# Sample tiles of a fused input projection, dealt over four column groups of TensorE

## The chip, the core and the metric

The kernel runs on one core of one Trainium2 chip. The metric is device time in microseconds (us) of one execution; lower is better. Engines are named as the profile names them: PE is TensorE's matmul, PEld its weight load, DVE VectorE, ACT ScalarE, POOL GpSimd, SP SyncE (here it only issues DMAs).

## What is computed

One inference step of a decoder with two layers, on 256 prompt tokens and 8 sample tokens (one new token of each of 8 sequences with a past of 1024). Each layer is a SwiGLU, a token mixer and a second SwiGLU, each with a residual and a layer norm. The mixer begins with one input projection, and its columns go to three groups of heads:

```python
(aq, ak, av, bq, bck, bcv, bsk, bsv, bwk, bwv, bg, cx, cg) = jnp.split(h @ lp['w_in'], offs, axis=-1)
...
kvc_new = jnp.stack([rope(heads(bck, B_KV_HEADS), pos), heads(bcv, B_KV_HEADS)], 2)
...
yc, h_last, conv_new = rglru(cx, cg, prefix, h0, lp['conv_w'], lp['conv_b'], lp['lru_wr'], lp['lru_br'], lp['lru_wi'], lp['lru_bi'], lp['lru_lam'])
```

For the sample tokens, the caches of the past (dilated windows, 32-row blocks compressed by a weighted sum, selected 64-row blocks, a window of 512) are read from DRAM through a page table.

## The kernel before

All matmuls against large weights are done in three products of rounded halves: a weight `w` is split by ACT into `w_high` (rounded, L1161) and by DVE into `w_low` (the rest, L1447), the activations likewise into `mix_x_high` and `mix_x_low`. `product` (L714 to L719) issues `w_low·x_high`, `w_high·x_low` and `w_high·x_high` for each 128-row chunk of the contraction; there are 8 chunks (`KC`).

The order of every engine is written out by hand, with semaphores between engines. Within a layer's mixer, `mix` on PE (L738) does the projection like this:

- four feature-major tiles from the first weight slot (C group), each followed by one `compress` but the first;
- then four groups g = 0 to 3 of 512 columns, one weight slot each (`WIN_USE + 1 + g`). Each group has three token tiles t: two of 128 prompt tokens and, for t = 2, the sample tile of 8 tokens (8 stationary columns, 512 moving columns, 24 matmuls). After every tile stands one `compress` (L741): four matmuls on four groups of 32 columns of the array, which add up 32-row blocks of the cached pages; it waits for `bc_weighted`. In g = 2 and 3 two tiles of cached keys are transposed after it (`key_tiles`, L930).
- after g = 0 stand four matmuls with the LRU's gate weights (L793), after g = 2 two transposes of final states (L799, L800) and one more `compress`.

After g = 3, `keys(l, 3)` transposes the keys of the fourth cache, which must have landed.

DVE's part (L1617 on) for each tile (g, t) is, in this order: for t > 0 and g < 3 one half of the next slot's `w_low` (`split_low`, L1447, 128x2048); then `weight()` (L1593), which scales the next four pages and increments `bc_weighted`; then it waits for the tile on `v_full`, reads it from PSUM, applies the rotary embedding (L1573 to L1576) and copies (L1630, L1635, L1640, L1641). After g = 0 it waits for ACT's gates (L1650), after g = 1 it does the LRU's scan and final states (L1656 to L1670), after g = 2 `weight()` again and a copy (L1674).

ACT splits the next slot (`split_w_in`), computes the LRU's gates after g = 0 (L1249 to L1256) and its square root (L1260), and copies the transposed keys out of PSUM (`keys`, L1342).

PSUM's banks go round in pairs: `bank_v` is emptied by DVE, `bank_a` by ACT. Before PE writes a pair's bank again, it waits until the tile two places before it was read.

SP issues, in order, the pages for `compress` (`load_bc`, L437; each set of four waits until the set two before was used by PE), the weight slots (L392), and the caches (`load_cache`, L414 to L425). The set of pages for the last `compress` of the projection waits for the `compress` after tile t = 0 of g = 3, and the fourth cache's twelve DMAs stand right behind it.

Of the kernel before, what the change touches and what calls it, by code (L numbers as in the profile page):

```python
# [70 lines left out]
GATES_DONE = 2 + 4 + 4 * EARLY + 2 + 5 + 1  # L71
# [40 lines left out]
def build(nc, x_prompt, x_sample, cache_a_kv, cache_bc_kv, cache_bs_kv, cache_bw_kv, state_c_h, state_c_conv,  # L112
# [6 lines left out]
    with ctx:  # L119
# [11 lines left out]
        def sem(name):  # L131
            return ctx.enter_context(nc.semaphore(name))
# [18 lines left out]
        warm = sb("warm", [P, 1])  # L151
        pt_sb = sb("pt_sb", [1, DEC * PAGES], I32)
# [27 lines left out]
        gelu = carve(2 * TOK).rearrange("p (c t) -> p c t", c=2)  # L180

# [11 lines left out]
        finals_t = carve(256)  # L193
        vcmp = squares[:, :, :].rearrange("p c t -> p (c t)")[:, 0:512]
# [129 lines left out]
        x_restored = sem("x_restored")  # L324
        hidden_high_done, hidden_ready = sem("hidden_high_done"), sem("hidden_ready")
# [280 lines left out]
        def _(pe):  # L606
# [131 lines left out]
            def mix(l):  # L738
# [33 lines left out]

                for g in range(4):
                    k = WIN_USE + 1 + g
                    for t in range(3):
                        r, col, _ = rows_of(t)
                        out = bank_v()
                        for c in range(KC):
                            last = product(out[0:r, :], mix_x_high[:, c, col], mix_x_low[:, c, col],
                                           *parts_of(k, c, slice(0, 512)), c == 0, c == KC - 1)  # L780
                        last.then_inc(v_full, 1)
                        compress()
                        if g >= 2:
                            early = 6 * (g - 2) + 2 * t
                            key_tiles(l, early // 4, (early % 4, early % 4 + 1))
                    if g == 0:

                        pe.wait_ge(lru_w_in, 16 * 8 * (l + 1))
                        pe.wait_ge(xc_ready, l + 1)
                        for c in range(2):  # L790
                            for i in range(2):
                                out = bank_a()
                                mm(out[:, 0:TOK], lru_w[:, c * 2 + i, :], xc[:, c, :], start=True, stop=True)\  # L793
                                    .then_inc(a_full, 1)
                    if g == 2:

                        pe.wait_ge(finals_ready, l + 1)
                        out = bank_v()
                        nc.tensor.transpose(out[0:36, 0:P], finals[:, 0, :], ident)  # L799
                        nc.tensor.transpose(out[0:36, P:2 * P], finals[:, 1, :], ident).then_inc(v_full, 1)  # L800
                        compress()
# [336 lines left out]
        def _(act):  # L1138
# [95 lines left out]
            def mix(l):  # L1234
# [7 lines left out]
                for c in range(2):  # L1242
                    ps = bank_a()
                    go(gelu[:, c, :], ps[:, 0:TOK], ACT.Gelu_apprx_tanh).then_inc(a_free, 1)
                split_w_in(2)
                for c in range(2):
                    for i, dst in enumerate((lru_r, lru_i)):
                        ps = bank_a()
                        go(dst[:, c, :], ps[:, 0:TOK], ACT.Sigmoid,  # L1249
                           bias=params[:, l, 66 + 2 * i + c:67 + 2 * i + c]).then_inc(a_free, 1)  # L1250
# [6 lines left out]
                split_w_in(3)  # L1257
                act.wait_ge(lru_f, l + 1)
# [5 lines left out]
                for b in range(EARLY):  # L1264
                    keys(l, b)
# [71 lines left out]
            def keys(l, b):  # L1337

                for i in range(4) if b < EARLY else (1, 3):
# [55 lines left out]
        def _(dve):  # L1395
# [30 lines left out]
            nc.vector.memset(eps[:, :], EPS).then_inc(eps_ready, 1)  # L1426

# [170 lines left out]

# [502 lines left out]
```

## Time and profile before

| | us |
|---|---|
| median of 3 runs | 1460.26 (1459.71 to 1460.3) |
| the profiled execution | 1459.3 |
| its span, first to last instruction | 1457.5 |
| PE busy in the span | 1302.7 (89%) |
| DVE busy | 806.6 (55%) |
| ACT busy | 523.8 (36%) |
| mean granted clock of TensorE | 0.939 |

Busy time is what instructions of an engine cover. A wait is shown as idle time before an instruction, with what ended it. The chain of waits follows the work that ended last back through whatever released it. A granted clock of 1.00 is TensorE's upper level (2.4 GHz), 0.50 its lower (1.2 GHz). An fp32 matmul is one instruction in the program and two in the trace, so a `compress` of four reads x8.

### The profile page before, as it was taken

Reading aid. Unit: us, or ns where it says so; the run is one execution under the profiler, and the core shown is the slowest. Engines: PE = TensorE matmul, PEld = TensorE weight load, DVE = VectorE, ACT = ScalarE, POOL = GpSimd, SP = SyncE. Lnnn points to the kernel's source line nnn. Section 1 sums busy time; section 2 is a strip of 40 time slices with the busy share of each in tenths; the row PEclk is TensorE's granted clock in tenths of the full one; section 3 lists DMA queues with packets and bytes.
Section 4 is the critical chain, followed back from the end, with each engine's and each line's share of the span. In section 5 each row is a group of like instructions: output and inputs, shape, how many; then the busy total and the mean of one; then the engine's idle time right before and its main releaser. Section 6 shows DMA issues by size and latency. Waiting matters only on the chain.

```text
span 1457.5 us, 24721 instructions
## 1 busy us (share of the span) xinstructions
PE 1302.7 (89%) x9806; PEld 1146.9 (79%) x9806; DVE 806.6 (55%) x1531; ACT 523.8 (36%) x768; POOL 94.5 (6%) x160
## 2 busy tenths in 40 slices
PE   6999997997777989999799999799877787999994
PEld 5999996564455789999799999775545566999993
DVE  5555547765565265554565553678464644555433
ACT  3433435222343153433354333433133434343331
POOL 9000001001000010000200000100100001000001
PEclk9999998998889989999989999899987898999997
DMA  7654573756072225545635555576522522554540
GB/s 255 207 191 144 159 227 128 243 180 211 10 215 67 79 98 190 192 139 160 213 120 174 173 159 178 187 229 203 178 94 89 144 77 96 174 173 155 160 120 30
DMA packets 254823, 226.70 MB, mean 156 GB/s; under 512 B 12628, under 2 KB 234946, under 8 KB 254594
## 3 DMA queue, kind: packets, MB, share of 16 engines
q1 hardware_dynamic: 250530, 220.79, 47.6%
q0 software_dynamic: 4192, 4.53, 0.9%
q8 instruction: 68, 1.11, 0.3%
q14 instruction: 33, 0.27, 0.1%
HBM read 221.42 MB, written 3.86 MB: 155 GB/s over the span
## 4 chain that ended last, share of the span: by engine, by line
PE 80%; DVE 11%; issue 3%; SPq 2%; ACT 2%; DMA 1%; POOL 0%; DVEq 0%; ACTq 0%
PE bank L717 21%; PE bank L718 20%; PE bank L719 20%; PE bank L639 7%; PE bank L880 3%; PE bank L942 1%; PE bank L726 1%; PE bank L727 1%; SPq L405 1%; DVE bc_pages L1846 1%; PE bank L992 1%; DVE bc_pages L1863 1%; DVE rstd L1746 1%; SPq L414 1%; DVE w_low L1447 1%
## 5 line engine op out<-in xcount | busy, mean ns | idle before, releaser
L717 PE MATMUL bank<-x_high,w_low 128*128 128x264 f32 x1408 | 408.0, 290 | 26.7 <-DVE x_low L1429 22.6
L718 PE MATMUL bank<-x_low,w_high 128*128 128x264 f32 x1408 | 404.7, 287 | 0.0
L719 PE MATMUL bank<-x_high,w_high 128*128 128x264 f32 x1408 | 404.2, 287 | 0.0
L1447 DVE TENSOR_TENSOR w_low<-weights,w_high 128x2048 fp32r<-128x2048 f32 (+1 forms) x172 | 347.8, 2039 | 69.7 <-ACT w_high L1161 53.8
L717 PEld LDWEIGHTS bank<-x_high,w_low 128*128 128x128 f32 x1408 | 270.4, 192 | 30.9 <-issue 27.9
L718 PEld LDWEIGHTS bank<-x_low,w_high 128*128 128x128 f32 x1408 | 271.5, 193 | 0.0
L719 PEld LDWEIGHTS bank<-x_high,w_high 128*128 128x128 f32 x1408 | 269.9, 192 | 0.0
L717 PE MATMUL bank<-hidden_high,w_low 128*128 128x264 f32 x704 | 204.9, 291 | 0.0
L719 PE MATMUL bank<-hidden_high,w_high 128*128 128x264 f32 x704 | 200.0, 284 | 0.0
L718 PE MATMUL bank<-hidden_low,w_high 128*128 128x264 f32 x704 | 199.6, 284 | 0.0
L1203 ACT ACTIVATE w_high<-weights 128x2048 fp32r<-128x2048 f32 (+1 forms) x88 | 163.8, 1861 | 6.3 <-DMA weights<-in_ffn_wu_dram 6.1
L1533 DVE TENSOR_TENSOR shared<-shared,bank 128x264 f32<-128x264 f32 x88 | 37.8, 429 | 192.9 <-PE bank L719 192.9
L1209 ACT ACTIVATE shared<-bank 128x264 f32<-128x264 f32 x88 | 34.5, 392 | 301.1 <-PE bank L719 301.1
L1161 ACT ACTIVATE w_high<-weights 128x1408 fp32r<-128x1408 f32 (+1 forms) x84 | 125.7, 1544 | 30.0 <-DMA weights<-in_w_in_dram 30.0
L717 PEld LDWEIGHTS bank<-hidden_high,w_low 128*128 128x128 f32 x704 | 132.4, 188 | 0.9
L718 PEld LDWEIGHTS bank<-hidden_low,w_high 128*128 128x128 f32 x704 | 132.4, 188 | 0.8
L719 PEld LDWEIGHTS bank<-hidden_high,w_high 128*128 128x128 f32 x704 | 132.7, 188 | 0.0
L563 POOL TENSOR_TENSOR z<-z,mean_sb 128x264 f32<-128x264 f32 x45 | 36.6, 847 | 1129.4 <-DVE mean_sb L1483 1129.4
L1171 ACT ACTIVATE ring<-z 128x264 f32<-128x264 f32 x48 | 20.3, 424 | 248.8 <-DVE z L1481 248.8
L1481 DVE SCALAR_TENSOR_TENSOR z<-bank,x 128x264 f32<-128x264 f32 x48 | 20.8, 432 | 149.9 <-PE bank L719 106.3
L717 PE MATMUL bank<-w_high,mix_x_low 128*128 128x512 f32 (+1 forms) x192 | 77.9, 405 | 0.0
L719 PE MATMUL bank<-w_high,mix_x_high 128*128 128x512 f32 (+1 forms) x192 | 75.8, 395 | 0.0
(311 smaller groups left out, 1694.5 us busy)
## 6 DMA issues: line engine op xcount, KB each, us to landing
weights<-in_ffn_wg_dram SPq DMA_DIRECT2D x44, 1024.0 KB, 5.2
weights<-in_ffn_wu_dram SPq DMA_DIRECT2D x44, 1024.0 KB, 7.5
weights<-in_ffn_wd_dram SPq DMA_DIRECT2D x64, 704.0 KB, 5.9
weights<-in_w_in_dram SPq DMA_DIRECT2D x20, 1024.0 KB, 5.9
bc_pages<-in_cache_bc_kv_dram SPq DMA_DIRECT2D x128, 128.0 KB, 2.3
ring<-in_cache_bs_kv_dram SPq DMA_DIRECT2D x96, 128.0 KB, 2.1
ring<-in_cache_bw_kv_dram SPq DMA_DIRECT2D x12, 512.0 KB, 4.0
weights<-in_cache_bs_kv_dram SPq DMA_DIRECT2D x32, 128.0 KB, 2.4
```

What stands on the lines that cost most here:

```text
L563: nc.gpsimd.tensor_tensor(z[:, c, :], z[:, c, :], mean_sb[:, :], ALU.subtract).then_inc(sub_done, 1)
L639: return mm(*a, skip_group_check=True, **k)
L717: mm(out, w_low, v_high, start=start, stop=False)
L718: mm(out, w_high, v_low, start=False, stop=False)
L719: return mm(out, w_high, v_high, start=False, stop=stop)
L880: last = mm(out, w[:, c, (g % 4) * P:(g % 4 + 1) * P], mixed[:, c, :], start=(c == 0), stop=(c == KC - 1))
L1161: go(high(k, half), raw(k, half), ACT.Copy).then_inc(high_done, 1)
L1203: go(high(k, q), raw(k, q), ACT.Copy).then_inc(high_done, 1)
L1209: go(silu[:, q, :], banks[2 * q][:, 0:TOK], ACT.Silu).then_inc(silu_done, 1)
L1447: tt(low(k, half), raw(k, half), high(k, half).bitcast(F32), ALU.subtract).then_inc(low_done, 1)
L1481: stt(z[:, g, :], banks[4 + g % 2][:, 0:TOK], factor, x[:, g, :], ALU.mult, ALU.add).then_inc(z_done, 1)
L1533: tt(h, h, banks[2 * q + 1][:, 0:TOK], ALU.mult).then_inc(hidden_done, 1)
```

## The change

The sample tile of each group g (t = 2) is computed in another way. The operands are no longer `mix_x_high` and `mix_x_low` of 8 tokens: DVE adds both, once a layer, to `last_rows` (fp32, the last 32 tokens of each chunk, of which the last 8 are the samples). `sample_tile` deals the 8 chunks over four groups of 32 stationary columns, two chunks to a group, in plain fp32 against `w_low` and `w_high`: 16 matmuls of 32 stationary and 512 moving columns, which leave four partial rows of sums in the four quarters of a bank of `bank_a`. ACT copies that bank to SBUF (`partial`, 128x512). After `compress`, PE waits for that copy and adds the four quarters with one more fp32 matmul against `quarters`, a matrix of ones and zeros (8 stationary columns), into the same `bank_v` bank and with the same `v_full` as before. DVE makes `quarters` once at the start.

```diff
+                def sample_tile(k):
+                    out = bank_a()
+                    for half in range(2):
+                        w = [[part_of_w.bitcast(F32) for part_of_w in parts_of(k, half * 4 + i, slice(0, 512))] for i in range(4)]
+                        for n_w in (1, 0):
+                            for i in range(4):
+                                last = part(out[i * 32:i * 32 + 32, :], last_rows[:, half * 4 + i, :], w[i][n_w],
+                                            start=half == 0 and n_w == 1, stop=half == 1 and n_w == 0)
+                    last.then_inc(a_full, 1)
+                if l == 0:
+                    pe.wait_ge(quarters_ready, 1)
+                pe.wait_ge(last_rows_ready, l + 1)
                 for g in range(4):
...
-                        out = bank_v()
-                        for c in range(KC):
-                            last = product(out[0:r, :], mix_x_high[:, c, col], mix_x_low[:, c, col],
-                                           *parts_of(k, c, slice(0, 512)), c == 0, c == KC - 1)
-                        last.then_inc(v_full, 1)
+                        if t == TT:
+                            sample_tile(k)
+                        else:
+                            out = bank_v()
...
                         compress()
+                        if t == TT:
+                            pe.wait_ge(a_free, made.now(a_full))
+                            mm(bank_v()[0:DEC, :], quarters[:, :], partial, start=True, stop=True).then_inc(v_full, 1)
```

On ACT, a copy `partial_sums()` stands after `split_w_in(2)`, after `split_w_in(3)`, and twice between the key copies of g = 2 and 3:

```diff
+                def partial_sums():
+                    ps = bank_a()
+                    go(partial, ps[:, :], ACT.Copy).then_inc(a_free, 1)
                 split_w_in(2)
+                partial_sums()
...
                 split_w_in(3)
+                partial_sums()
...
-                for b in range(EARLY):
-                    keys(l, b)
+                keys(l, 0)
+                partial_sums()
+                keys(l, 1)
+                keys(l, 2, (0, 1))
+                partial_sums()
+                keys(l, 2, (2, 3))
```

On DVE, once at the start and once a layer (behind `split_low(l, WIN_USE + 1)`):

```diff
+            dve.wait_ge(consts_in, 16)
+            reduce(quarters[:, :], ident.rearrange("p (g r) -> p r g", r=32)[:, 32 - DEC:32, :], AX_X, ALU.add).then_inc(quarters_ready, 1)
...
+                dve.wait_ge(low_x_ready, (3 * l + 2) * KC)
+                tt(last_rows[:, :, :], mix_x_high[:, :, TOK - 32:TOK].bitcast(F32), mix_x_low[:, :, TOK - 32:TOK].bitcast(F32), ALU.add)\
+                    .then_inc(last_rows_ready, 1)
```

Lines after the new ones move down: L639 becomes L643 (`part`), L793 L817, L942 L966.

PE, before: the end of the sample tile of g = 0 and what follows it (L639 is `compress`, L793 the LRU's gate matmuls).

```order
L717 MATMUL bank<-w_high,mix_x_low 8x512
L718 MATMUL bank<-w_low,mix_x_high 8x512
L719 MATMUL bank<-w_high,mix_x_high 8x512
L639 MATMUL bank<-bc_pages,consts 32x256 [waits bc_weighted]
L639 MATMUL bank<-bc_pages,consts 32x256 x3
L793 MATMUL bank<-shared,lru_w 128x264 [waits a_free,xc_ready,lru_w_in]
L793 MATMUL bank<-shared,lru_w 128x264 [waits a_free] x3
```

PE, after: the same place, whole (the 16 matmuls of the sample tile, `compress`, the sum of the quarters on L806, the LRU's matmuls).

```order
L643 MATMUL bank<-w_low,shared 32x512 [waits low_done,a_free]
L643 MATMUL bank<-w_low,shared 32x512 x3
L643 MATMUL bank<-w_high,shared 32x512 x4
L643 MATMUL bank<-w_low,shared 32x512 [waits low_done]
L643 MATMUL bank<-w_low,shared 32x512 x3
L643 MATMUL bank<-w_high,shared 32x512 x4
L643 MATMUL bank<-bc_pages,consts 32x256 [waits bc_weighted]
L643 MATMUL bank<-bc_pages,consts 32x256 x3
L806 MATMUL bank<-shared,quarters 8x512 [waits v_free,a_free]
L817 MATMUL bank<-shared,lru_w 128x264 [waits a_free,xc_ready,lru_w_in]
L817 MATMUL bank<-shared,lru_w 128x264 [waits a_free] x3
```

What made the tile's `v_full` stood ahead of `compress`; it now stands behind it, and behind ACT's copy.

DVE, before and after alike (line numbers apart): the same place, from the half of `w_low` to the reading of the sample tile.

```order
L1447 TENSOR_TENSOR w_low<-weights,w_high 128x2048 [waits v_free,high_done]
L1593 TENSOR_TENSOR bc_pages<-bc_pages,cmp_w 128x1024 [waits bc_in1]
L1573 TENSOR_TENSOR shared<-bank,consts 8x512 [waits v_full]
```

Nothing moved here: `weight()` (L1593), for which `compress` waits, is still behind the half of `w_low`.

PE, after: ahead of the sample tile of g = 2 (L966 are the key transposes into the two banks of `bank_a`).

```order
L966 MATMUL bank<-consts,ring 128x128 [waits a_free,kv_in_ring0]
L966 MATMUL bank<-consts,ring 128x128 x3
L966 MATMUL bank<-consts,ring 128x128 [waits a_free]
L966 MATMUL bank<-consts,ring 128x128 x3
L643 MATMUL bank<-w_low,shared 32x512 [waits low_done,a_free]
```

The sample tile's first matmul stood on `bank_v` and now waits for `a_free`, that is for ACT's copy of the first of the two key tiles just ahead of it.

## Rows read from the trace of the kernel before

**Rows 1.** The page, part 4: the chain that ended last, by engine

```profile
PE 80%; DVE 11%; issue 3%; SPq 2%; ACT 2%; DMA 1%; POOL 0%; DVEq 0%; ACTq 0%
```

**Rows 2.** The chain of waits, 248 to 345: start us, us, what

```profile
267.42 0.66 PE bank L793 x2
...
277.03 0.64 PE bank L639 x8
...
289.71 0.41 DVE shared L1573
...
310.90 0.41 DVE shared L1573
...
313.39 1.24 DVE bc_pages L1593
...
322.42 0.33 SPq L437
...
336.61 3.92 DMA ring<-in_cache_a_kv_dram
340.58 3.30 PE bank L942 x16
```

**Rows 3.** PE's timeline, sample tile of g = 0: start, us, line, tiles

```profile
261.13 0.39 PE L717 MATMUL bank<-w_high,mix_x_low 128*8 128x512 f32 x1
...
266.78 0.64 PE L639 MATMUL bank<-bc_pages,consts 128*32 128x256 f32 x8
267.35 2.44 PE L793 MATMUL bank<-shared,lru_w 128*128 128x264 f32 x8
```

**Rows 4.** PE's timeline, fp32 matmuls on four column groups (sample scores, 430 to 433)

```profile
430.80 0.59 PE L639 MATMUL bank<-weights,shared 128*32 128x512 f32 x1
430.80 0.61 PE L639 MATMUL bank<-ring,shared 128*32 128x512 f32 x3
431.23 0.59 PE L639 MATMUL bank<-weights,shared 128*32 128x512 f32 x1
```

**Rows 5.** DVE's timeline beside the sample tile of g = 0

```profile
262.90 2.29 DVE L1447 TENSOR_TENSOR w_low<-weights,w_high 128x2048 fp32r<-128x2048 f32 x1 [0.15 <-DVE shared L1576]
265.11 1.22 DVE L1593 TENSOR_TENSOR bc_pages<-bc_pages,cmp_w 128x1024 f32<-128x1024 f32 x1
266.88 0.68 DVE L1573 TENSOR_TENSOR shared<-bank,consts 8x512 f32<-8x512 f32 x1 [0.56 <-PE bank L719]
```

**Rows 6.** DVE's timeline, `weight()` beside the sample tiles of g = 1 and 2

```profile
287.46 1.22 DVE L1593 TENSOR_TENSOR bc_pages<-bc_pages,cmp_w 128x1024 f32<-128x1024 f32 x1
...
308.51 1.22 DVE L1593 TENSOR_TENSOR bc_pages<-bc_pages,cmp_w 128x1024 f32<-128x1024 f32 x1
```

**Rows 7.** ACT's timeline: copies of two key tiles; the first LRU gates

```profile
304.92 1.09 ACT L1342 ACTIVATE ring<-bank 128x512 f32<-128x512 f32 x2 [4.78 <-PE bank L942]
...
268.10 0.93 ACT L1249 ACTIVATE shared<-bank,params 128x264 f32<-128x264 f32 x2 [14.82 <-PE bank L793]
```

**Rows 8.** DVE's timeline: `weight()` after a wait, layer 0 early and layer 1 late

```profile
245.51 1.23 DVE L1593 TENSOR_TENSOR bc_pages<-bc_pages,cmp_w 128x1024 f32<-128x1024 f32 x1 [1.89 <-DMA bc_pages<-in_cache_bc_kv_dram]
...
1022.91 0.27 DVE L1635 COPY z<-bank 8x128 f32<-8x128 f32 x1
1023.55 1.23 DVE L1593 TENSOR_TENSOR bc_pages<-bc_pages,cmp_w 128x1024 f32<-128x1024 f32 x1 [0.37 <-DMA bc_pages<-in_cache_bc_kv_dram]
```

**Rows 9.** PE's timeline: three instructions that PE had idled for (idle in brackets)

```profile
314.68 0.64 PE L639 MATMUL bank<-bc_pages,consts 128*32 128x256 f32 x8 [2.00 <-DVE bc_pages L1593]
...
372.22 0.30 PE L962 MATMUL bank<-consts,mean_sb 128*64 128x128 f32 x1 [2.31 <-DVE mean_sb L1834]
...
380.14 1.17 PE L1084 MATMUL bank<-consts,weights 128*128 128x128 f32 x8 [2.68 <-DVEq L1972]
```

**Rows 10.** Stretches after those: A:B, us, PE, PEld, DVE, ACT, POOL busy, then granted clock

```profile
317.00:323.00 6.00, 6.00 (x37) 4.47 (x36) 3.00 (x10) 0.72 (x2) 0.35 (x1) 1.00 0.40 117
...
372.30:377.00 4.70, 4.18 (x41) 3.42 (x43) 2.93 (x12) 2.88 (x7) 0.00 (x0) 1.00 0.01 3
...
382.00:385.30 3.30, 3.30 (x16) 2.72 (x18) 1.14 (x5) 0.21 (x1) 0.00 (x0) 0.50 0.00 0
```

More of the change, by code:

```diff
@@ L70 @@
 V_LAYER = 2 + 12 + 1 + 1 + 5 + 1 + 1 + 2 * (2 * HALF + 3 + 6) - 2 * EARLY
-GATES_DONE = 2 + 4 + 4 * EARLY + 2 + 5 + 1
+GATES_DONE = 2 + 4 + 4 + 4 * EARLY + 2 + 5 + 1
 A_LAYER = GATES_DONE + (1 + PAIRS) + (1 + 2 * PAIRS) + 2 * (2 * HALF - EARLY - 1)
@@ L151, in build @@
         warm = sb("warm", [P, 1])
+        quarters = sb("quarters", [P, DEC])
         pt_sb = sb("pt_sb", [1, DEC * PAGES], I32)
@@ L180, in build @@
         gelu = carve(2 * TOK).rearrange("p (c t) -> p c t", c=2)
+        last_rows = carve(160 + KC * 32)[:, 160:].rearrange("p (c t) -> p c t", c=KC)
         lru_i = feats[:, 0:2, :]
@@ L193, in build @@
         finals_t = carve(256)
+        partial = squares[:, :, :].rearrange("p c t -> p (c t)")[:, 0:512]
         vcmp = squares[:, :, :].rearrange("p c t -> p (c t)")[:, 0:512]
@@ L324, in build @@
         x_restored = sem("x_restored")
+        quarters_ready, last_rows_ready = sem("quarters_ready"), sem("last_rows_ready")
         hidden_high_done, hidden_ready = sem("hidden_high_done"), sem("hidden_ready")
@@ L776, in mix @@
                         r, col, _ = rows_of(t)
-                        out = bank_v()
-                        for c in range(KC):
-                            last = product(out[0:r, :], mix_x_high[:, c, col], mix_x_low[:, c, col],
-                                           *parts_of(k, c, slice(0, 512)), c == 0, c == KC - 1)
-                        last.then_inc(v_full, 1)
+                        if t == TT:
+                            sample_tile(k)
+                        else:
+                            out = bank_v()
+                            for c in range(KC):
+                                last = product(out[:, :], mix_x_high[:, c, col], mix_x_low[:, c, col],
+                                               *parts_of(k, c, slice(0, 512)), c == 0, c == KC - 1)
+                            last.then_inc(v_full, 1)
                         compress()
+                        if t == TT:
+                            pe.wait_ge(a_free, made.now(a_full))
+                            mm(bank_v()[0:DEC, :], quarters[:, :], partial, start=True, stop=True).then_inc(v_full, 1)
                         if g >= 2:
@@ L1335, in mix, with keys @@
                 square_chunks(3 * l + 1, ahead)
-            def keys(l, b):
-                for i in range(4) if b < EARLY else (1, 3):
+            def keys(l, b, tiles=range(4)):
+                for i in tiles if b < EARLY else (1, 3):
                     ps = bank_a()
```

## The prediction

> **What bounds the kernel now.** I read the page first: most of the chain that ended last lies on PE [rows 1], so the first question is whether PE's time in the changed stage counts in full. The second view is that chain within layer 0's projection [rows 2]. The reader is to see that it leaves PE at three of the four sample tiles. After g = 0 it goes through the LRU matmuls (267.42) to ACT and DVE and comes back at the compression of 277.03; after g = 1 and g = 2 it begins at DVE's reading of the sample tile (289.71, 310.90). After g = 2 it runs through `weight()` (313.39), a compression, PE's next prompt tile and the compression behind that, to SP's page loads (322.42), behind which the fourth cache is issued, and to that cache's landing (336.61 plus 3.92). Only then do the keys start (340.58). So the stage is bound by a ring of PE, DVE and SP, not by PE alone. What the sample tiles of g = 0, 1 and 2 do to this ring is the change's price; the sample tile of g = 3 lies beside SP's loads and can neither gain nor lose, since PE waits for the cache after it.
>
> **What the change removes and adds on PE.** A sample tile now takes 5.65 us from its first matmul to the compression, and 6.22 to the next work (261.13, 266.78, 267.35 [rows 3]). The new tile's form stands in the trace already: fp32 matmuls of 32 stationary and 512 moving columns on four groups run side by side, four of them every 0.43 us (430.80 to 431.23 [rows 4]). 16 matmuls are 32 such instructions, 8 rounds, 3.44 us. The sum of the quarters is one fp32 matmul, two instructions of 0.43 at the pace of the same rows: 0.86 us, and its second one ends about 0.6 after it starts [rows 4], so DVE can begin 0.43 + 0.62 + 0.04 = 1.09 us after the sum starts (0.04: the distance from a tile's end to DVE's start). The compression costs 0.57 (266.78 to 267.35 [rows 3]). On PE alone that is 3.44 + 0.57 + 0.86 = 4.87 instead of 6.22.
>
> The Trainium skill (TensorE: Matmul & The Clock Gate, Part 3) gives three column tiles of 32 by 512 a speedup of 2.38, not 3. By that rate four would give 3.17, and the tile an estimated 13.8 / 3.17 = 4.3 us. It would end after `weight()` at g = 2 only, and add some 0.2 us a layer; the rows above show the full four.
>
> **Where the tile has to wait.** The compression behind the sample tile waits for `weight()`, and DVE gets there only after half a `w_low` (262.90, 2.29 us) [rows 5]. At g = 0 `weight()` ends at 265.11 + 1.22 = 266.33. Until now that was just ahead of the tile's end (266.78); the new tile ends at 261.13 + 3.44 = 264.57 and then stands 1.8 us. What is queued behind the waiting instruction is the sum of the quarters, and for that DVE waits. So, from the end W of `weight()`: compression at W + 0.05 (313.39 + 1.24 = 314.63, then 314.68 [rows 2, 9]), sum at W + 0.62, next work on PE at W + 1.48, DVE's reading at W + 1.71.
>
> - g = 0: the LRU matmuls start at 266.33 + 1.48 = 267.81 instead of 267.35 [rows 3]: +0.46. ACT is idle there and waits for them [rows 7], DVE waits for ACT, so the chain moves by +0.46. DVE's later reading of the tile is hidden by that same wait.
> - g = 1: W = 287.46 + 1.22 + 0.46 = 289.14 [rows 6]; reading at 290.85 instead of 289.71 [rows 2]: +1.14, handed on by DVE's unbroken work up to the next compression.
> - g = 2: the tile starts late, since its bank must first be read by ACT: a key copy of 0.6 begins at 304.92 [rows 7], so about 305.6 instead of 305.1, all plus 1.14. It ends at about 310.2; W = 308.51 + 1.22 + 1.14 = 310.87 [rows 6] is later still. Reading at 312.58 instead of 310.90 [rows 2]: +1.68.
> - Then `weight()`, the compression at 314.68 + 1.68 = 316.36, the prompt tile of g = 3 and SP's loads move as one: +1.68 in layer 0. In layer 1, `weight()` waits for its pages: the copy before it ends at 1023.18 and it would start 0.14 after that, but starts at 1023.55 [rows 8], so 0.23 of the shift is swallowed: +1.45.
>
> Sum: 3.1 us. What costs nothing: `last_rows` (some 0.4 us of DVE, bounded by its ops of 256 columns, 0.41 [rows 2]) lies ahead of a wait of 1.89 for pages [rows 8] and costs 0.4 a layer if that cover goes. ACT's copies (0.6 [rows 7]) end before the sum's start, W + 0.62, at all three tiles; without the wait for `weight()` they would be next, as below. `quarters` lies beside PE's first transposes. The wait for `a_free` at g = 2 is covered by the later W.
>
> **TensorE's clock.** After g = 2, PE's work ended at 314.68 - 2.00 = 312.68 [rows 9]. It now ends at W + 1.48 = 312.35 plus the 1.31 of keys and state transposes, 313.66, and the compression comes at 316.36: an idle stretch of 2.70 instead of 2.00. After 2.00 the clock stayed at 1.00 (317 to 323), after 2.31 too; after 2.68 (380.14) it was at 0.50 from 382.0 to 385.3 [rows 9, 10]. I take the fall, since 2.70 is nearest to 2.68. It would hit the prompt tile of g = 3, which PE fills without a gap and which the chain runs through. 3.3 us at half the clock do half the work: 1.65 us each layer, 3.3 us in all. The other end is nothing, as after 2.31; and above, one more fall at g = 0, where PE idles 1.8 us.
>
> Total 3.1 + 3.3 = 6.4 us. On the profiled execution's own 1459.3 (span 1457.5 and 1.8 around it) this makes 1465.7; the median of the runs is 1.0 above that execution, so I forecast 1466.7.
>
> **The rivals.** 0.2% is 2.9 us, about what a measurement of this kernel can tell from no change.
>
> - *The clock holds* in one layer or both: the shifts of `weight()` alone, 1463.4 to 1465.0. For it: 2.31 and 2.00 held. Against it: 2.68 fell, in a stretch otherwise no busier.
> - *The saving arrives (faster).* This needs `weight()` to be done when the new tile is, that is DVE 1.8 us earlier at g = 0. Then the sum starts when ACT's copy is done: 3.44 + 0.2 (the tail of the last matmul) + 0.6 + 0.1 = 4.35 after the tile's start, DVE reads at 5.44 instead of 5.75, and the LRU starts at 5.21 instead of 6.22. That is -1.0 at g = 0 and -0.3 at g = 1 and g = 2 each, 1.6 a layer: 1457.0. Against it: nothing in the change moves `weight()` or the `w_low` ahead of it. By the Trainium skill (TensorEngine Tiling (Array Packing), PSUM Bottleneck) tiling speeds up TensorE and not what empties PSUM; the idle 0.56 before DVE's reading [rows 5] agrees that DVE has little room.
> - *Not as it says:* the groups run one after another. 32 x 0.43 = 13.8 us a tile, 8 us more at each of three tiles a layer, beyond 1505. Rows 4 speak against it.
> - *More falls of the clock* at g = 0 or g = 1: 1.65 each, 1468.4 to 1470.
> - *Nothing to see:* DVE and SP swallow the shift as the pages did in layer 1: 1460 to 1463.
>
> **How the numbers follow.** Forecast (both falls) 0.45; the clock holds in one or both 0.28; more falls 0.10; nothing to see 0.09; faster 0.06; one after another 0.02. The range reaches from within "nothing to see" (1461.5) to the first of "more falls" (1469.0). Slower by over 0.2%: 0.45 + 0.10 + 0.02 and most of the clock's 0.28, whose low end is at the bound, 0.77; within 0.2%: 0.17; faster: 0.06.
>
> **What the profile after would show.** Right: eight rounds of 0.43 in each sample tile; the compression behind it idle for 1.3 to 1.8 us at g = 0 and 1, released by `weight()`, and for about 0.6 at g = 2; DVE reading sample tiles 1.1 to 1.7 us later; 2.7 us of idle PE ahead of g = 3 and a clock of 0.50 soon after; the keys' wait for the fourth cache no shorter than 3.6. Wrong: no idle time before those compressions, or `weight()` earlier than now; a sum of the quarters released by ACT and not by the compression; SP's loads issued no later than before although the compressions are.

## The result, and the profile after

| | before | after |
|---|---|---|
| median | 1459.31 us | 1466.5 us (1461.51 to 1472.87, 20 runs) |
| ratio to before | | 1.0046, 95% interval [1.0034, 1.0058] |
| PE busy in the span | 1302.7 us | 1294.3 us |

The change makes the kernel slower by 0.46%, which is 6.7 us (the medians lie 7.2 us apart), although PE has 8.4 us less to do, as part 1 of the page of the changed kernel says:

```profile
PE 1294.3 (89%) x9886; PEld 1142.2 (78%) x9886; DVE 807.6 (55%) x1534; ACT 528.3 (36%) x776; POOL 94.5 (6%) x160
```

The first profiled execution (called "after" below) took 1461.51 us, one of the fastest of its kernel. A second one of the same kernel ("again") took 1465.76, near the median, so the main readings are made there. Below is PE's timeline in "again" at the sample tile of g = 0 (answering to [rows 3]) and then around the compression ahead of g = 3, in layer 0 and layer 1 ([rows 9]): start us, us, line, operation, and in brackets the idle time ahead and what ended it.

```profile
260.33 0.64 PE L643 MATMUL bank<-bc_pages,consts 128*32 128x256 f32 x8
260.79 1.04 PE L643 MATMUL bank<-w_low,shared 128*32 128x512 f32 x8
261.65 1.04 PE L643 MATMUL bank<-w_high,shared 128*32 128x512 f32 x8
262.51 1.04 PE L643 MATMUL bank<-w_low,shared 128*32 128x512 f32 x8
263.36 1.04 PE L643 MATMUL bank<-w_high,shared 128*32 128x512 f32 x8
266.16 0.64 PE L643 MATMUL bank<-bc_pages,consts 128*32 128x256 f32 x8 [1.75 <-DVE bc_pages L1630]
266.61 1.02 PE L806 MATMUL bank<-shared,quarters 128*8 128x512 f32 x2
267.56 1.16 PE L817 MATMUL bank<-shared,lru_w 128*128 128x264 f32 x4
...
310.52 0.64 PE L643 MATMUL bank<-bc_pages,consts 128*32 128x256 f32 x8 [0.58 <-DVE bc_pages L1630]
310.98 1.02 PE L806 MATMUL bank<-shared,quarters 128*8 128x512 f32 x2
...
315.80 0.64 PE L643 MATMUL bank<-bc_pages,consts 128*32 128x256 f32 x8 [2.56 <-DVE bc_pages L1630]
...
1029.98 0.98 PE L643 MATMUL bank<-bc_pages,consts 128*32 128x256 f32 x8 [3.51 <-DVE bc_pages L1630]
```

The reader is to see three things. The sample tile itself is what it was meant to be: four times eight fp32 instructions every 0.86 us, 3.6 us from the first start to the last end (264.40). Then PE stands for 1.75 us until DVE's `weight()` (L1630) is done, and only then come the compression, the sum of the quarters and the LRU. And ahead of g = 3 it now stands 2.56 us where it stood 2.00, and in layer 1 of this execution 3.51 where it stood 2.23.

DVE's timeline of "again" shows the other side ([rows 5, 6, 8]): at g = 0 (262.68 to 267.67), at g = 1, and `weight()` for its pages in layer 1.

```profile
262.68 2.29 DVE L1484 TENSOR_TENSOR w_low<-weights,w_high 128x2048 fp32r<-128x2048 f32 x1 [0.15 <-DVE shared L1613]
264.88 1.22 DVE L1630 TENSOR_TENSOR bc_pages<-bc_pages,cmp_w 128x1024 f32<-128x1024 f32 x1
267.67 0.68 DVE L1610 TENSOR_TENSOR shared<-bank,consts 8x512 f32<-8x512 f32 x1 [1.57 <-PE bank L806]
...
287.65 1.22 DVE L1630 TENSOR_TENSOR bc_pages<-bc_pages,cmp_w 128x1024 f32<-128x1024 f32 x1
290.44 0.41 DVE L1610 TENSOR_TENSOR shared<-bank,consts 8x256 f32<-8x256 f32 x1 [1.57 <-PE bank L806]
...
1028.70 1.23 DVE L1630 TENSOR_TENSOR bc_pages<-bc_pages,cmp_w 128x1024 f32<-128x1024 f32 x1 [1.09 <-DMA bc_pages<-in_cache_bc_kv_dram]
```

DVE does `weight()` as late as before, then idles 1.57 us until the sum of the quarters has gone through PE. ACT's copy had long been done by then; its timeline in "again":

```profile
264.47 0.60 ACT L1272 ACTIVATE shared<-bank 128x512 f32<-128x512 f32 x1 [12.71 <-PE bank L643]
```

Last, the clock behind the compression ahead of g = 3. First "again", then "after" (stretch A:B, us, busy time of PE, PEld, DVE, ACT, POOL, then the granted clock, DMA share and GB/s; [rows 10] has the same of before, layer 0):

```profile
316.80:320.20 3.40, 3.40 (x10) 2.66 (x9) 1.19 (x1) 0.00 (x0) 1.68 (x4) 0.50 0.50 131
1030.20:1033.50 3.30, 3.30 (x14) 2.12 (x7) 1.28 (x2) 0.00 (x0) 2.05 (x4) 0.50 0.33 89
```

```profile
316.00:322.00 6.00, 6.00 (x37) 4.43 (x36) 2.44 (x8) 0.13 (x1) 0.94 (x2) 1.00 0.41 118
1026.00:1029.40 3.40, 3.40 (x9) 2.64 (x8) 1.23 (x1) 0.00 (x0) 1.52 (x3) 0.50 0.43 129
```

In "again" TensorE ran at its lower level behind that place in both layers, in "after" only in layer 1. The fall in layer 0 makes 1.5 of the 4.25 us between the two executions; another 1.5 lies ahead of this stage already (243.96 against 242.44, below).

To set the traces side by side, I count from the second compression of each layer's projection (244.19 in layer 0 of before, 242.44 in "after", 243.96 in "again"), since the start of a layer differs by up to 1.8 us between these three executions. "g3" is the compression ahead of g = 3, "+1" the compression behind the prompt tile that follows it, "keys" the first transpose of the fourth cache:

| us from there | layer 0: g3, +1, keys | layer 1: g3, +1, keys |
|---|---|---|
| before | 70.49, 76.83, 96.39 | 70.71, 77.05, 96.67 |
| after (1461.51) | 71.83, 78.16, 97.91 | 71.82, 79.72, 99.79 |
| again (1465.76) | 71.84, 79.72, 99.41 | 72.77, 80.66, 100.24 |

Between g3 and +1 lie 6.34 us at the upper clock and about 7.9 where it fell: 1.54 a fall. In "again" the two layers come to the keys 3.02 and 3.57 us late, together 6.6; the whole execution is 6.5 us longer than the profiled one of before (1459.3). So in this execution the difference is made in this stage, and what lies behind it gives next to nothing back.

### The profile page after: what moved, and what is told of

It is laid out like the page before. It is cut to its first block, busy times and chain, and to the rows that moved or that the text cites. A ratio compares the mean times of both kernels' runs of the same rounds, so it can differ in the third digit from the quotient of the medians.

```text
span 1459.7 us, 24901 instructions
## 1 busy us (share of the span) xinstructions
PE 1294.3 (89%) x9886; PEld 1142.2 (78%) x9886; DVE 807.6 (55%) x1534; ACT 528.3 (36%) x776; POOL 94.5 (6%) x160
## 4 chain that ended last, share of the span: by engine, by line
PE 78%; DVE 13%; ACT 3%; issue 2%; SPq 2%; DMA 1%; POOL 0%; DVEq 0%; ACTq 0%
PE bank L721 20%; PE bank L722 20%; PE bank L723 20%; PE bank L643 7%; PE bank L904 3%; PE bank L966 2%; DVE w_low L1484 2%; PE bank L730 1%; PE bank L731 1%; DVE bc_pages L1630 1%; DVE bc_pages L1885 1%; PE bank L1016 1%; SPq L409 1%; DVE rstd L1785 1%; PE bank L1108 1%
## 5 line engine op out<-in xcount | busy, mean ns | idle before, releaser
L721 PE MATMUL bank<-w_high,mix_x_low 128*128 128x512 f32 x128 | 52.8, 413 | 0.0
L723 PE MATMUL bank<-w_high,mix_x_high 128*128 128x512 f32 x128 | 51.1, 400 | 0.0
```

Source lines behind the costliest of these rows:

```text
L721: mm(out, w_low, v_high, start=start, stop=False)
L723: return mm(out, w_high, v_high, start=False, stop=stop)
```

## The experiments

What decides a verdict is the median and the ratio to the kernel before on the same chip, and for the clock the mean granted clock of all executions of a kernel:

| | median us | ratio, 95% interval | mean clock of its executions |
|---|---|---|---|
| before (20, 31, 35, 23 and 17 runs) | 1459.31, 1460.11, 1458.94, 1459.77, 1459.22 | | median 0.938 to 0.939 |
| after | 1466.5 | 1.0046 [1.0034, 1.0058] | 0.931 to 0.938, median 0.934 |
| again | 1467.2 | 1.0045 [1.0032, 1.0058] | 0.932 to 0.936, median 0.934 |
| sum_first | 1460.42 | 1.0004 [0.9992, 1.0016] | 0.931 to 0.937, median 0.934 |
| weight_first | 1459.46 | 0.9995 [0.9982, 1.0008] | 0.931 to 0.937, median 0.934 |
| filler | 1469.55 | 1.0048 [1.0032, 1.0065] | 0.930 to 0.937, median 0.932 |
| only_g3 | 1458.91 | 0.9999 [0.9985, 1.0013] | median 0.938 |
| only_g2 | 1459.58 | 0.9999 [0.9987, 1.0011] | median 0.939 |
| only_g01 | 1463.55 | 1.0025 [1.0010, 1.0040] | 0.927 to 0.939, median 0.936 |
| filler2 | 1464.88 | 1.0033 [1.0016, 1.0050] | median 0.938 |
| before_delay | 1465.99 | 1.0045 [1.0026, 1.0064] | 0.930 to 0.936, median 0.932 |
| after_delay | 1467.34 | 1.0049 [1.0034, 1.0065] | 0.936 to 0.939, median 0.937 |
| weight_filler | 1459.2 | 0.9993 [0.9980, 1.0006] | 0.932 to 0.938, median 0.934 |
| both | 1461.8 | 1.0020 [1.0007, 1.0033] | 0.930 to 0.937, median 0.934 |

The five medians of before were taken beside these kernels: 20 runs beside after; 31 beside again, sum_first, weight_first and filler; 35 beside only_g3, only_g2, only_g01 and filler2; 23 beside before_delay, after_delay and weight_filler; 17 beside both.

The mean clock does not give the time by itself: sum_first, weight_first and weight_filler have the 0.934 of the changed kernel and about the time of before, and filler2 has the 0.938 of before and is 4.8 us slower by the ratio.

A profile is one execution, and not always a typical one: those of only_g2 (1465.4), only_g01 (1477.33) and weight_first (1466.79) were the slowest of their kernels, those of after (1461.51), before_delay (1461.51), after_delay (1464.52) and both (1457.7) the fastest.

### again: a second profile of the same kernel

> The changed kernel itself once more, for a second profiled execution beside the first (1461.51 us, clock 0.938). Theory: after its median of 1466.5, about +2.6 us against the kernel before come from compressions that wait for weight() (the profile after shows +1.5 us in layer 0 and +1.1 in layer 1 at the end of the wait ahead of g = 3), and the rest, 4 to 5 us, from falls of TensorE's clock after the 2.56 us of idle PE ahead of g = 3, which fell in layer 1 and held in layer 0 in the first profile. A typical execution should then show the same waits (1.75, 1.28 and 0.57 us ahead of the three compressions) and a lower clock behind g = 3 in both layers. Rival (the cost is in PE's own new instructions): longer tiles than 3.5 us, or a wait that differs. 1466 expected, 1461 to 1468.

The waits ahead of the three compressions are those of the first profile (1.75, 1.28, 0.58), and in this execution the clock fell in both layers, as the theory had it. PE's tiles are no longer than 3.6 us.

### sum_first: the sum of the quarters ahead of the compression

```diff
-                        compress()
                         if t == TT:
                             pe.wait_ge(a_free, made.now(a_full))
                             mm(bank_v()[0:DEC, :], quarters[:, :], partial, start=True, stop=True).then_inc(v_full, 1)
+                        compress()
```

> The sum of the quarters goes ahead of the compression behind the sample tile, so that DVE's reading hangs on ACT's copy and no longer on weight(). Theory of the wait: the LRU starts 0.9 us earlier than in the changed kernel at g = 0, the reading comes 1.0 us earlier at g = 1 and 0.35 at g = 2: 2.25 a layer, 4.5 in all. The idle time of PE ahead of g = 3 becomes about 2.1 us, as in the kernel before, so the extra clock falls go as well: about 1457.5 to 1459, against 1459.3 before. Rival (the cost is in the new instructions or in the copies, wherever they stand): no less than 1465.

The 6 us went, with no instruction taken away: the price was the order, not the new work. The median stayed 1.4 us above the range that was foretold (1457.5 to 1459). PE's timeline of sum_first at g = 0 and ahead of g = 3 in both layers:

```profile
265.65 1.02 PE L805 MATMUL bank<-shared,quarters 128*8 128x512 f32 x2 [0.72 <-ACT shared L1272]
266.68 0.64 PE L643 MATMUL bank<-bc_pages,consts 128*32 128x256 f32 x8
...
314.15 0.65 PE L643 MATMUL bank<-bc_pages,consts 128*32 128x256 f32 x4 [2.13 <-DVE bc_pages L1630]
...
1025.12 0.66 PE L643 MATMUL bank<-bc_pages,consts 128*32 128x256 f32 x4 [3.05 <-DVE bc_pages L1630]
```

The sum is now released by ACT and hides the wait for `weight()`. The compression ahead of g = 3 comes at 69.66, 0.83 us earlier than before, in layer 0; in layer 1 at 70.58, since `weight()` waits for its pages. But the clock fell in this execution after only 2.13 us, against the expectation, and took the gain: the next compression is at 77.51, later than before's 76.83.

```profile
314.20:317.40 3.20, 3.20 (x13) 1.99 (x14) 0.23 (x1) 0.00 (x0) 2.05 (x4) 0.50 0.45 125
```

### weight_first: `weight()` ahead of the half of `w_low`

```diff
+                        if t == TT:
+                            weight()
                         if t and g < 3:
                             split_low(l, WIN_USE + 2 + g, (t - 1,))
-                        weight()
+                        if t != TT:
+                            weight()
```

> In the changed kernel DVE does weight() ahead of the half of w_low at the sample tiles (t = 2, g < 3); the rest as changed. Theory: no wait of the compression at g = 0 to 2; the LRU 1.65 us earlier than in the changed kernel, the reading 1.0 earlier at g = 1 and 0.35 at g = 2, 3.0 a layer, 6.0 in all. The idle time ahead of g = 3 stays at about 2.6 us, so the clock's part (4 to 5 us) stays: about 1460.5. Against the kernel before's waits this would be 3.4 us faster, with the clock 1 us slower. If the clock's part is of another origin: about 1456. Rival (the cost is not the wait for weight()): 1465 or more.

PE's timeline of weight_first: the compression follows the tile at once, the sum waits 0.21 for ACT.

```profile
264.95 0.64 PE L643 MATMUL bank<-bc_pages,consts 128*32 128x256 f32 x8
265.80 1.02 PE L806 MATMUL bank<-shared,quarters 128*8 128x512 f32 x2 [0.21 <-ACT shared L1272]
...
313.68 0.64 PE L643 MATMUL bank<-bc_pages,consts 128*32 128x256 f32 x8 [2.56 <-DVE bc_pages L1630]
```

So the wait for `weight()` was the cause of the first three microseconds, shown from DVE's side too: 7 us less than the changed kernel. The compression ahead of g = 3 comes 1.45 us (layer 0, 69.04) and 1.22 us (layer 1, 69.49) earlier than in the kernel before. It is worth nothing measurable in the median. The traced execution, the slowest of the twelve, shows one way in which it is lost: the clock fell in both layers, and +1 stands at 76.92 and 77.36, where before had 76.83 and 77.05.

```profile
314.50:317.70 3.20, 3.20 (x8) 2.47 (x8) 0.08 (x1) 0.00 (x0) 1.85 (x4) 0.50 0.56 140
1024.50:1027.70 3.20, 3.20 (x14) 1.92 (x7) 0.88 (x2) 0.00 (x0) 2.05 (x4) 0.50 0.46 125
```

This is the saving of the prediction's faster rival, arrived and taken back. The other eleven executions were not traced; their mean clocks (0.933 to 0.937) lie below the usual 0.938 to 0.939 of before too.

### only_g3, only_g2, only_g01: one group at a time

```diff
-                        if t == TT:
+                        if t == TT and g in (3,):
                             sample_tile(k)
```

In only_g2 this is `(2,)`, in only_g01 `(0, 1)`. The sum of the quarters and ACT's copy go along; the other groups are as in the kernel before.

> Only the sample tile of g = 3 in the new form; g = 0, 1 and 2 as before. Theory: that tile lies beside SP's loads for the fourth cache, PE waits for the cache afterwards, so no difference from the kernel before (1460.1), within 1 us. Rival (the new form has a price of its own, some 0.8 us a tile): 1461.5 to 1462.

> Only the sample tile of g = 2 in the new form. Theory: 0.5 us a layer from the wait for weight(), and PE's idle time ahead of g = 3 grows from 2.00 to about 2.56 us, so that the clock falls behind it in more executions, 1.6 us each: 1462.5 to 1464 against 1460.1 before, and the profile at 0.50 behind the compression ahead of g = 3 in one layer or both. Rival (the clock has no part in it): 1461.

> Only the sample tiles of g = 0 and 1 in the new form. Theory: +0.45 at the LRU of g = 0 and +0.96 in all at g = 1, in each layer, less what the wait for pages swallows in layer 1; the idle time ahead of g = 3 stays at 2.00, so no more clock falls there: 1461.5 to 1462 against 1460.1. Rival (every new tile costs the same through clock or PE): half of the whole change's 6.6 us, 1463.4.

only_g3 is as foretold: the tile beside SP's loads neither gains nor loses. PE's timelines show the tile's saving turned into a longer wait for the fourth cache, 4.10 in only_g3 (first two lines) for 3.58 in before (last line):

```profile
335.34 1.09 PE L966 MATMUL bank<-consts,weights 128*128 128x128 f32 x8
340.53 0.44 PE L966 MATMUL bank<-consts,ring 128*128 128x128 f32 x2 [4.10 <-DMA ring<-in_cache_a_kv_dram]
...
340.58 0.74 PE L942 MATMUL bank<-consts,ring 128*128 128x128 f32 x4 [3.58 <-DMA ring<-in_cache_a_kv_dram]
```

only_g2 was a miss, 1459.58 for 1462.5 or more. The idle time ahead of g = 3 is 2.57, as in the whole change, and yet nothing is lost in the median. In its traced execution, the slowest of the eleven, the clock was down behind the 2.57 of layer 0 and held behind the 2.57 of layer 1. PE's timeline, then the stretches behind:

```profile
313.59 0.65 PE L643 MATMUL bank<-bc_pages,consts 128*32 128x256 f32 x4 [2.57 <-DVE bc_pages L1627]
...
1031.12 0.64 PE L643 MATMUL bank<-bc_pages,consts 128*32 128x256 f32 x8 [2.57 <-DVE bc_pages L1627]
```

```profile
313.60:319.70 6.10, 6.10 (x20) 4.24 (x21) 1.49 (x2) 0.00 (x0) 2.05 (x4) 0.50 0.39 118
1031.20:1037.20 6.00, 6.00 (x32) 4.51 (x32) 1.42 (x2) 0.00 (x0) 2.05 (x4) 1.00 0.42 120
```

only_g01 lost more than was foretold for its waits (+4.6 by the medians, +3.6 by the ratio, against 1.9). Its median is that of the rival by which every new tile costs the same (1463.4), but only_g2 and only_g3, whose tiles cost nothing measurable, speak against that rival. How much of the loss lies beyond the waits is open: the interval reaches down to 1.5 us, and in the traced execution, by far the slowest, g3 came 1.16 and 1.79 us later than in before. There the idle time ahead of g = 3 in layer 0 was short, 2.18, and yet the clock fell behind it:

```profile
318.20:321.40 3.20, 3.20 (x9) 2.46 (x9) 1.23 (x1) 0.00 (x0) 1.12 (x3) 0.50 0.48 136
```

So the length of the idle stretch does not decide by itself. What g = 0 and 1 do to it is to move it by one microsecond. That gave a new theory: it matters when the stretch comes.

### before_delay and after_delay: the same idle stretch, later

```diff
                         pe.wait_ge(xc_ready, l + 1)
+                        for n in range(8):
+                            mm(banks[5][:, 0:TOK], mix_x_high[:, n % KC, 0:P], mix_x_high[:, n % KC, :], start=n == 0, stop=n == 7)
                         for c in range(2):
```

This stands ahead of the LRU's matmuls of g = 0; in after_delay, made from the changed kernel, there are 20.

> The kernel before, with eight matmuls of 128x264 on a bank that nothing reads (8 x 0.125 = 1.0 us) ahead of the LRU's matmuls of g = 0, in each layer: all that follows in the projection comes 1.0 us later, PE's idle time ahead of g = 3 stays at 2.0 us. Theory A (an idle stretch of the same length brings the clock down or not by when it comes; the shift of about 1 us at g = 0 and 1 moved it to where it does): +2.0 for the delay and up to 1.6 a layer for a clock that now falls behind g = 3, 1462.5 to 1464 against 1459 to 1460 before, with 0.50 behind the compression ahead of g = 3 in the profile. Theory B (the length of the idle time decides, 2.0 holds): +2.0 at most, 1461 to 1462, and 1.00 behind g = 3.

> The changed kernel with twenty such matmuls (20 x 0.125 = 2.5 us) at the same place: everything behind comes 2.5 us later, the idle time ahead of g = 3 stays at 2.6. Theory A: the idle stretch leaves the moment at which it brought the clock down, so that 2.5 us more work a layer cost less than they are: +5.0 less up to 3.2 for the clock, 1468 to 1469, with 1.00 behind g = 3 in at least one layer. Theory B: +5.0, 1471.5 to 1472, and 0.50 behind g = 3 as in the second profile of the changed kernel.

These two speak for the new theory, though not with its numbers: it had 1462.5 to 1464 for before_delay, where 1465.99 came, and 1468 to 1469 for after_delay, where 1467.34 came. The kernel before, with 1.0 us of extra work a layer and nothing of the change, loses 6.2 us, about as much as the change does; 2.0 of them are the delay itself. The changed kernel with another 2.4 us a layer (g3 at 74.24 and 74.25) loses 0.8 by the medians, for 4.8 us of added work. Against before, the waits of the changed kernel (by g3 in the table above, 2.5 to 3.4 us over both layers) and the added 4.8 would make 7.3 to 8.2 us; 7.6 came by the medians and 7.1 by the ratio, which leaves nothing for the clock. All nine executions of before_delay have a clock of 0.930 to 0.936, below the usual 0.938 to 0.939 of before; all nine of after_delay have 0.936 to 0.939, above the 0.934 of the changed kernel. PE's timeline of before_delay: the added matmuls, and the two compressions ahead of g = 3, with the stretches behind them.

```profile
265.42 1.24 PE L791 MATMUL bank<-mix_x_high 128*128 128x264 f32 x8
...
313.86 0.64 PE L639 MATMUL bank<-bc_pages,consts 128*32 128x256 f32 x8 [2.16 <-DVE bc_pages L1595]
...
1024.20 0.64 PE L639 MATMUL bank<-bc_pages,consts 128*32 128x256 f32 x8 [2.12 <-DVE bc_pages L1595]
```

```profile
314.00:320.00 6.00, 6.00 (x32) 4.44 (x27) 1.35 (x2) 0.00 (x0) 2.06 (x4) 1.00 0.46 130
1025.70:1028.90 3.20, 3.20 (x9) 2.47 (x8) 0.51 (x1) 0.00 (x0) 1.17 (x3) 0.50 0.49 134
```

The fastest of its nine executions is the traced one; it held in layer 0 after 2.16 us and fell in layer 1 after 2.12. That fall is worth 1.5 us; more of this execution's lower clock lies behind the keys of layer 1, as the same stretch shows in before_delay, first, and in before, second:

```profile
1055.00:1095.00 40.00, 29.85 (x214) 18.79 (x214) 23.98 (x103) 12.45 (x44) 0.00 (x0) 0.71 0.32 101
1055.00:1095.00 40.00, 29.09 (x231) 18.69 (x229) 25.85 (x111) 12.05 (x43) 0.00 (x0) 0.83 0.29 92
```

Where a typical execution of before_delay loses its 6.2 us is thus not shown. Nor is the delay an empty one: it is made of matmuls, and no run separates the moment from what these matmuls themselves do to the clock, only that 8 of them went with a lower clock and 20 with a higher one.

In after_delay, traced in its fastest execution, the stretches are 2.56 and 2.57 us long, as in "after", and the clock held behind both:

```profile
316.51 0.64 PE L643 MATMUL bank<-bc_pages,consts 128*32 128x256 f32 x8 [2.56 <-DVE bc_pages L1632]
...
1030.23 0.64 PE L643 MATMUL bank<-bc_pages,consts 128*32 128x256 f32 x8 [2.57 <-DVE bc_pages L1632]
```

```profile
316.60:322.60 6.00, 6.00 (x32) 4.50 (x32) 1.41 (x2) 0.00 (x0) 2.06 (x4) 1.00 0.42 121
1030.30:1036.30 6.00, 6.00 (x32) 4.52 (x32) 1.43 (x2) 0.00 (x0) 2.06 (x4) 1.00 0.41 119
```

### filler, filler2, weight_filler, both: can the clock be kept up?

```diff
+                        for c in range(3):
+                            product(banks[5][:, :], mix_x_high[:, c, 0:P], mix_x_low[:, c, 0:P],
+                                    *parts_of(WIN_USE + 4, c, slice(0, 512)), c == 0, c == 2)
                         compress()
...
+                for n in range(24):
+                    mm(banks[5][:, 0:TOK], mix_x_high[:, n % KC, 0:P], mix_x_high[:, n % KC, :], start=n == 0, stop=n == 23)
                 keys(l, 3)
```

filler has the first of these, ahead of the compression ahead of g = 3; filler2 has both; weight_filler is weight_first with the first; "both" is sum_first and weight_first together, without any of these.

> The changed kernel with nine more matmuls of 128x512 (about 2.1 us) on a bank that nothing reads, behind the transposes of the final states and ahead of the compression, in each layer: they fill most of the idle 2.56 us ahead of g = 3, and the work on the path stays as it is. Theory of the clock: no more falls behind that place, 1.6 us for each that now happens, so 1463 to 1464.5 against 1466.5. Rival (the clock is not the cause of the rest): 1466.5, or somewhat more if the nine end after weight().

> As the kernel with nine more matmuls ahead of g = 3, and 24 more of 128x264 (about 3.1 us) ahead of the keys of the fourth cache, on the bank that nothing reads, to fill the 4 us in which PE waits for that cache. In the first filler the clock held behind g = 3 in both layers and then was at 0.50 for 17.1 us from the wait for the cache on (341.4 to 358.5), and its time did not go down. If the filled stretch only moved the fall to the next idle one, filling both gives the waits alone: 1459.3 + 2.6, less up to 1.6 a layer for the fall that the kernel before has there too: 1459 to 1462. If the extra matmuls themselves bring the clock down, or falls move on to later stretches: 1466 or more.

> weight_first with the nine matmuls ahead of g = 3: the waits for weight() are gone (by weight_first's profile the compression ahead of g = 3 comes 1.45 and 1.2 us earlier than in the kernel before, counted from the start of the projection's token tiles) and the idle stretch in which its clock fell is filled. If what was gained reaches the keys of the fourth cache: 1456 to 1457.5, faster than both kernels. If the clock falls later instead, as in the first filler, or SP's loads swallow it: 1459 to 1463.

> The changed kernel with both orders: weight() ahead of the half of w_low at the sample tiles, and the sum of the quarters ahead of the compression. No PE work of the projection then waits for weight() at g = 0 to 2. By the waits alone the compression ahead of g = 3 comes about 1.4 us earlier in layer 0 than in the kernel before and 0.5 to 1.2 in layer 1, which would give 1457 to 1458 against 1459 to 1460. If the clock or the wait for the fourth cache swallows it again, as in sum_first, weight_first and weight_filler: within 1 us of the kernel before.

Filling the idle stretch does keep the clock up behind it, but the time of filler did not go down (1469.55, where 1463 to 1464.5 was expected): in its traced execution the clock fell at the wait for the fourth cache instead and stayed down for 17.1 us (341.4 to 358.5), where in before it was down for 3.4 (341.0 to 344.4).

```profile
316.50:322.50 6.00, 6.00 (x32) 4.44 (x24) 1.33 (x2) 0.00 (x0) 2.05 (x4) 1.00 0.44 119
341.50:358.40 16.90, 16.24 (x57) 9.85 (x58) 6.48 (x10) 3.15 (x7) 3.20 (x6) 0.50 0.72 243
```

filler2 filled that wait as well and missed its expectation (1462 at most) by 2.9 us: the clock then fell behind the first keys.

```profile
344.00:349.30 5.30, 4.78 (x33) 3.56 (x33) 4.42 (x5) 2.15 (x5) 1.59 (x3) 1.00 0.80 272
349.60:356.20 6.60, 6.60 (x21) 3.10 (x21) 1.97 (x5) 0.78 (x2) 0.00 (x0) 0.50 0.77 240
```

In weight_filler the gain reaches the keys of layer 0 (95.17 against 96.39), and goes behind them. The same stretch in weight_filler, first, and in before, second; the two executions began the stage within 0.05 us of each other:

```profile
371.90:378.50 6.60, 6.21 (x29) 5.04 (x29) 3.04 (x12) 2.23 (x5) 0.00 (x0) 0.50 0.00 0
```

```profile
371.90:378.50 6.60, 4.73 (x45) 3.72 (x45) 4.72 (x24) 4.78 (x16) 0.00 (x0) 1.00 0.01 2
```

"both" has g3 at 69.67 and 69.72, 0.8 and 1.0 us earlier than before, where 1.4 was expected in layer 0, and less early than weight_first in either layer. Its traced execution took 1457.7, but most lie above 1460, at clocks of 0.930 to 0.936, and the median is 2.6 us above before: neither of its two expectations came. None of the four beats the kernel before by more than the measurement can tell.

## Why the prediction was right, and where it was not

The forecast was 1466.7, the measurement 1466.5. That they lie so close is partly luck: the 6.4 us were added to a base of 1460.3, the median of three runs, while the 20 runs of before that stand beside the result have 1459.31, so the change is 7.2 us by the medians and 6.7 by the ratio. Base and size were off in opposite directions. By its steps:

- **The tile on PE.** 3.44 us of pace were foretold, 3.43 came (260.79 to 263.36 is three quarters of it, 2.57). The Trainium skill (TensorE: Matmul & The Clock Gate, Part 3) would have made it an estimated 4.3. The trace does not agree, four column groups ran at the full fourfold here: in "both" two such instructions on one group alone start 0.43 apart (L805, 263.43 and 263.86), and in "again" eight on four groups take 0.86.
- **The wait for `weight()`.** It was there at all three tiles, and sum_first and weight_first show from two sides that it is the cause. The LRU came 0.44 us later in "again", foretold 0.46. The term "DVE's reading at W + 1.71" was too large: from the end of `weight()` (264.88 + 1.22 = 266.10) to the reading (267.67) it is 1.57. The sum starts 0.45 after the compression (266.16 to 266.61), not 0.57, and the reading 1.06 after that, not 1.09. Twice 0.14 too much: at g = 1 0.96 and not 1.14, ahead of g = 3 1.35 and not 1.68.
- **Layer 1.** I let 0.23 of the shift be swallowed by the pages. In "after" the shift was 1.11 (no wait for pages), in "again" 2.06, where `weight()` waited 1.09 for them: the pages do not only swallow, they also add, and it differs between executions. Over both layers the waits come to 2.5 in "after" and 3.4 in "again"; 3.1 was foretold.
- **What costs nothing.** only_g3 shows the tile of g = 3 at zero. ACT's copies were done by 265.07, 1.5 us ahead of the sum at g = 0.
- **The clock.** The size was right: 1.54 us a fall, foretold 1.65, and "again", whose time is near the median, has it in both layers. (Where the clock stayed down twice as long, in layer 0 of only_g2 and layer 1 of sum_first, a fall cost 2.8 and 2.6.) The reason was not. I chose the fall "since 2.70 is nearest to 2.68", that is by the length of the idle stretch. The stretch became 2.56, and stretches of 2.56 or 2.57 held four times (after, layer 0; only_g2, layer 1; after_delay, both) and were followed by a fall as often (again, layer 0; after, layer 1; weight_first, layer 0; only_g2, layer 0), while 2.12 to 2.18 were followed by one as well (sum_first, before_delay, only_g01). What the change does to the clock it may do by the microsecond of shift at g = 0 and 1 alone: before_delay has that shift and nothing else of the change, and it has the lower clock and the loss. That it is the shift is argued from these runs, not shown in a trace of a typical execution. The right sum rested here on a rule that the runs refute, and this part of the hit was luck; with a shift 2.4 us larger, as in after_delay, the same rule would have been wrong by 3 us.
- **The rivals.** "The saving arrives" asked for `weight()` to be done in time, and weight_first gave it that. The saving came (1.45 and 1.22 us), and the clock behind it took it back. The rival lacked that second step: 1457.0 was foretold for it, 1459.46 came. How typical that second step is, only the mean clocks say.

What the moment of a fall is measured from, and why the clock stays down 17.1 us in one execution and 3.4 in another, these runs do not settle. The Trainium skill (TensorE: Matmul & The Clock Gate, Part 1) says that what the chip watches runs on by itself and does not begin anew with a kernel, so that the point of a change of the clock varies from run to run. The spread of one kernel's executions here (1461.51 to 1472.87) would fit that, but no run shows what this spread comes of.

## What to carry to other kernels

An instruction put between a producer and its reader hands on every wait that stands ahead of it on its engine: look at what the shortened work now waits for before you count what it saves, and put a small dependent matmul ahead of, not behind, an unrelated wait. In a stage like this one, with idle stretches of 2.0 to 3.5 us on TensorE, a shift of one microsecond a layer came with 4 us more than itself (before_delay); so measure a change of that size over many executions, look at the granted clock beside the time, and test it against the old kernel with a mere delay of the same size before you believe in a mechanism.

## What the runs showed of the hardware that was not expected

1.0 us of added work a layer cost 6.2 us in the kernel before, and 2.4 us a layer cost 0.8 in the changed one. Idle stretches of TensorE of one and the same length, 2.57 us, were followed by a clock of 0.50 and of 1.00 within one execution. That fp32 matmuls of 32 columns on four column groups run fully side by side, eight instructions every 0.86 us, was expected from [rows 4] and held for a whole tile.
